# Moving the tensor engine's operands to multiples of 512 bytes

**Profile.** The page is one execution under the profiler, slowest core; times in us unless marked ns, Lnnn a source line. Parts: engine busy times, 40 slices in busy tenths (PEclk is TensorE's granted clock), DMA queues, the critical chain, the costliest instruction groups (busy, mean ns, idle before and its releaser), DMA issues.

```text
span 1213.9 us, 16206 instructions
## 1 busy us (share of the span) xinstructions
PE 1179.2 (97%) x5517; PEld 950.3 (78%) x5517; DVE 839.5 (69%) x1270; ACT 547.7 (45%) x890; POOL 521.8 (43%) x418
## 2 busy tenths in 40 slices
PE   6999999999999999999999999999999999999997
PEld 4777777678888778778788788978888888888886
DVE  6389977878768888888888788868433333342357
ACT  5536543875273343343343376651533433432530
POOL 1237875846256865865965843222003003003002
PEclk9999999999999999999999999999999999999999
DMA  8823521023032342333332200044333323323331
GB/s 235 263 70 122 166 77 53 1 74 109 28 120 89 97 129 91 105 116 103 104 105 103 86 1 1 1 174 104 105 104 87 115 94 87 121 86 94 115 104 69
DMA packets 126852, 118.62 MB, mean 98 GB/s; under 512 B 5773, under 2 KB 99530, under 8 KB 126794
## 3 DMA queue, kind: packets, MB, share of 16 engines
q1 hardware_dynamic: 126794, 117.86, 31.4%
HBM read 107.34 MB, written 10.50 MB: 97 GB/s over the span
## 4 chain that ended last, share of the span: by engine, by line
PE 81%; DVE 8%; POOL 5%; issue 3%; ACT 2%; DMA 1%; POOLq 0%; DVEq 0%; SPq 0%; ACTq 0%
PE g_bank L1765 14%; PE g_bank L1767 14%; PE g_bank L1766 14%; PE wide L1765 10%; PE wide L1767 10%; PE wide L1766 10%; PE g_bank L1940 3%; PE g_bank L1711 2%; POOL wlo L477 2%; POOL rows L898 1%; PE wide L1888 1%; DVE logit L1102 1%; DVE win L651 1%; DVE score L1028 1%; PE wide L1833 1%
## 5 line engine op out<-in xcount | busy, mean ns | idle before, releaser
L477 POOL TENSOR_TENSOR wlo<-wring,whi 128x1024 fp32r<-128x1024 f32 x93 | 228.6, 2458 | 185.9 <-ACT whi L1611 117.2
L1765 PE MATMUL g_bank<-xhi,whi 128*128 128x512 f32 (+1 forms) x736 | 286.9, 390 | 2.1 <-DVE xlo L717 1.5
L1611 ACT ACTIVATE whi<-wring 128x1024 fp32r<-128x1024 f32 x120 | 127.1, 1059 | 356.4 <-PE wide L1767 179.8
L1767 PE MATMUL g_bank<-xhi,wlo 128*128 128x512 f32 (+1 forms) x736 | 283.7, 385 | 0.0
L1766 PE MATMUL g_bank<-xlo,whi 128*128 128x512 f32 (+1 forms) x736 | 283.7, 385 | 0.0
L477 DVE TENSOR_TENSOR wlo<-wring,whi 128x1024 fp32r<-128x1024 f32 x65 | 83.6, 1287 | 193.8 <-ACT whi L1611 192.7
L1765 PE MATMUL wide<-whi,hhi 128*128 128x512 f32 x480 | 190.3, 396 | 0.2
L1766 PE MATMUL wide<-wlo,hhi 128*128 128x512 f32 x480 | 189.6, 395 | 0.0
L1767 PE MATMUL wide<-whi,hlo 128*128 128x512 f32 x480 | 189.6, 395 | 0.0
L1765 PEld LDWEIGHTS g_bank<-xhi,whi 128*128 128x128 f32 x736 | 138.3, 188 | 37.2 <-issue 4.8
L1767 PEld LDWEIGHTS g_bank<-xhi,wlo 128*128 128x128 f32 x736 | 138.3, 188 | 30.5
(11 more groups left out here) (267 smaller groups left out, 1975.1 us busy)
## 6 DMA issues: line engine op xcount, KB each, us to landing
wring<-in_w_up SPq DMA_DIRECT2D x64, 512.0 KB, 4.1
wring<-in_w_down SPq DMA_DIRECT2D x64, 512.0 KB, 3.7
wring<-in_w_in SPq DMA_DIRECT2D x26, 512.0 KB, 4.3
wring<-in_w_o SPq DMA_DIRECT2D x16, 512.0 KB, 4.8
rows<-in_x SPq DMA_DIRECT2D x8, 512.0 KB, 4.8
normalized_rows<-rows SPq DMA_DIRECT2D x8, 512.0 KB, 5.9
rows<-normalized_rows SPq DMA_DIRECT2D x4, 512.0 KB, 5.1
emb_stage<-normalized_rows SPq DMA_DIRECT2D x4, 512.0 KB, 4.7
```

The source lines that it names most:

```text
L477: eng.tensor_tensor(parts_of(name, lo_tile(name)), parts_of(name, wring[n % 4]), parts_of(name, hi_tile(name)).bitcast(F32), ALU.subtract) ...
L1611: nc.scalar.activation(whi[(R[("mlp", c, 0)] + j) % 2][:, :], wring[(first + j + 2) % 4][:, :], ACT.Copy)\
L1765: nc.tensor.matmul(out_ap, w_hi, m_hi, start=first, stop=False)
L1767: return nc.tensor.matmul(out_ap, w_lo, m_hi, start=False, stop=last)
```

**Timings so far.**

- median of 3 runs: 1216.28 us (1215.42 to 1216.48)
- span of the profiled execution: 1213.9 us
- matmuls in it: 5517
- busy: PE, DVE, ACT, POOL: 97%, 69%, 45%, 43%
- granted TensorE clock, mean: 0.998
- read from HBM, written: 107.34 MB, 10.50 MB

**Task.**

```python
x = layer_norm(x, emb_ln_g, emb_ln_b)
proj = x @ w_in                      # pool 512 | q 512 | c 128 | iq 512 | ik 64 | iw 8
pool_out = grouped(causal_multiscale_pool(u_pool)) * pool_scale
c = rms_norm(c, kv_norm_g)
o_lat = dsa_sparse_attention(q_lat, c, iq, ik, iw, rel_bias)   # top 256 keys, softmax, blocks of 128
mix = concat([pool_out, attn_out]) @ w_o
x = layer_norm(ALPHA * x + mix, ln1_g, ln1_b)
ff = square(relu(x @ w_up)) @ w_down                           # 1024 -> 4096 -> 1024
x = layer_norm(ALPHA * x + ff, ln2_g, ln2_b)
```

**Patch.** The arena starts at the next multiple of 512 bytes, its size becomes 116.5 KB, and the parts that lay at .25 KB move to .5 KB (`win`, which TensorE doesn't read, stays at 68.125). Fourteen small tables that lay behind the other tiles are allocated ahead of the arena. Every tile behind the arena up to the first small one therefore starts at a multiple of 512 as well. No instruction is added, removed or put in another order.

```diff
+LINE = 512
...
-        arena_at = -(-nc.sbuf_base // 32) * 32
-        sb("arena", [P, (arena_at - nc.sbuf_base + int(116.25 * KB)) // 4])
+        vecs = sb("vecs", [P, 21])
+        hist = sb("hist", [P, 4, HIST])
+        idx_w = sb("idx_w", [P, NB, HEADS])
...
+        exp_rec = sb("exp_rec", [P, 2, 4])
+        first_free = -(-nc.sbuf_base // 32) * 32
+        arena_at = -(-first_free // LINE) * LINE
+        sb("arena", [P, (arena_at - first_free + int(116.5 * KB)) // 4])
...
-        probs_hi = [part("probs_hi0", 0, [P, NB, 2, P], F32R), part("probs_hi1", 88.25, [P, NB, 2, P], F32R)]
+        probs_hi = [part("probs_hi0", 0, [P, NB, 2, P], F32R), part("probs_hi1", 88.5, [P, NB, 2, P], F32R)]
...
-        pooledT = part("pooledT", 72.25, [P, 2, CHUNK])
+        pooledT = part("pooledT", 72.5, [P, 2, CHUNK])
...
-        latT = part("latT", 112.25, [P, S])
-        v_part = [part(f"v_part{n}", kb, [P, D], F32R) for n, kb in enumerate((72, 76, 104.25, 108.25, 112.25))]
+        latT = part("latT", 112.5, [P, S])
+        v_part = [part(f"v_part{n}", kb, [P, D], F32R) for n, kb in enumerate((72, 76, 104.5, 108.5, 112.5))]
...
-        park_at = ((32, 36, 64, 68, 72, 76, 88.25, 92.25), (32, 36, 40, 44, 48, 52, 56, 60))
+        park_at = ((32, 36, 64, 68, 72, 76, 88.5, 92.5), (32, 36, 40, 44, 48, 52, 56, 60))
...
-        latT_hi = part("latT_hi", 80.25, [P, S], F32R)
+        latT_hi = part("latT_hi", 80.5, [P, S], F32R)
...
-        key_hi = part("key_hi", 96.25, [P, S], F32R)
+        key_hi = part("key_hi", 96.5, [P, S], F32R)
...
-        v_early = part("v_early", 76.25, [P, D], F32R)
+        v_early = part("v_early", 76.5, [P, D], F32R)
```

More of the change, by code:

```diff
@@ L181, in bank @@
             return g_bank[G[name] % 4]
-        arena_at = -(-nc.sbuf_base // 32) * 32
-        sb("arena", [P, (arena_at - nc.sbuf_base + int(116.25 * KB)) // 4])
+        vecs = sb("vecs", [P, 21])
+        hist = sb("hist", [P, 4, HIST])
+        idx_w = sb("idx_w", [P, NB, HEADS])
+        stats = sb("stats", [P, CB, 12])
+        mean_var = sb("mean_var", [P, 6 * CB, 2])
+        rstd = sb("rstd", [P, 6 * CB])
+        power = sb("power", [P, 1])
+        shift = sb("shift", [P, CB])
+        csum = sb("csum", [P, NB])
+        crstd = sb("crstd", [P, NB])
+        top8 = sb("top8", [P, 2, 8])
+        neg_max = sb("neg_max", [P, 2])
+        exp_sum = sb("exp_sum", [P, 2, 4])
+        exp_rec = sb("exp_rec", [P, 2, 4])
+        first_free = -(-nc.sbuf_base // 32) * 32
+        arena_at = -(-first_free // LINE) * LINE
+        sb("arena", [P, (arena_at - first_free + int(116.5 * KB)) // 4])
         def part(name, kb, shape, dt=F32):
@@ L191, in layer @@
         xlo = part("xlo", 16, [P, KT, CHUNK], F32R)
-        probs_hi = [part("probs_hi0", 0, [P, NB, 2, P], F32R), part("probs_hi1", 88.25, [P, NB, 2, P], F32R)]
-        probs_lo = [part("probs_lo0", 8, [P, NB, 2, P], F32R), part("probs_lo1", 96.25, [P, NB, 2, P], F32R)]
+        probs_hi = [part("probs_hi0", 0, [P, NB, 2, P], F32R), part("probs_hi1", 88.5, [P, NB, 2, P], F32R)]
+        probs_lo = [part("probs_lo0", 8, [P, NB, 2, P], F32R), part("probs_lo1", 96.5, [P, NB, 2, P], F32R)]
         logit = part("logit", 16, [P, 2, S])
@@ L213, in layer @@
         win = part("win", 68.125, [P, 2, HIST + CHUNK])
-        pooledT = part("pooledT", 72.25, [P, 2, CHUNK])
-        other0 = part("other0", 82.25, [P, 2, 2 * P])
-        rec_wide0 = part("rec_wide0", 86.25, [P, 2, 2 * P])
+        pooledT = part("pooledT", 72.5, [P, 2, CHUNK])
+        other0 = part("other0", 82.5, [P, 2, 2 * P])
+        rec_wide0 = part("rec_wide0", 86.5, [P, 2, 2 * P])
         wuv_raw = part("wuv_raw", 38, [P, HEADS * HD])
-        gains = part("gains", 104.25, [P, 2, D])
-        latT = part("latT", 112.25, [P, S])
-        v_part = [part(f"v_part{n}", kb, [P, D], F32R) for n, kb in enumerate((72, 76, 104.25, 108.25, 112.25))]
+        gains = part("gains", 104.5, [P, 2, D])
+        latT = part("latT", 112.5, [P, S])
+        v_part = [part(f"v_part{n}", kb, [P, D], F32R) for n, kb in enumerate((72, 76, 104.5, 108.5, 112.5))]
         relu_h = part("relu_h", 64, [P, 2, CHUNK])
@@ L230, in layer @@
         end_lo = [part(f"end_lo{u}", 16 + 4 * u, [P, D], F32R) for u in range(4)]
[L231 to L234, removed]
-        latT_hi = part("latT_hi", 80.25, [P, S], F32R)
-        work = part("work", 84.25, [P, S])
-        latT_lo = part("latT_lo", 84.25, [P, S], F32R)
-        pool_out0 = part("pool_out0", 88.25, [P, 4, CHUNK])
-        key_hi = part("key_hi", 96.25, [P, S], F32R)
-        key_lo = part("key_lo", 100.25, [P, S], F32R)
-        emb_rows_g = part("emb_rows_g", 88.25, [P, 2, D])
-        emb_stage = part("emb_stage", 96.25, [P, 2, D])
+        craw = part("craw", 76.5, [P, CB, LAT])
+        squares = part("squares", 78.5, [P, CB, LAT])
+        lat_val = part("lat_val", 78.5, [P, CB, LAT])
+        val = part("val", 80.5, [P, 2, CHUNK])
+        latT_hi = part("latT_hi", 80.5, [P, S], F32R)
+        work = part("work", 84.5, [P, S])
+        latT_lo = part("latT_lo", 84.5, [P, S], F32R)
+        pool_out0 = part("pool_out0", 88.5, [P, 4, CHUNK])
+        key_hi = part("key_hi", 96.5, [P, S], F32R)
+        key_lo = part("key_lo", 100.5, [P, S], F32R)
+        emb_rows_g = part("emb_rows_g", 88.5, [P, 2, D])
+        emb_stage = part("emb_stage", 96.5, [P, 2, D])
         def head_mask(m, k0, k1):
@@ L263, in layer @@
         poolw = sb("poolw", [P, 4, P])
-        vecs = sb("vecs", [P, 21])
         relb = sb("relb", [NBUCKET, HEADS])
@@ L267, in layer @@
         count = sb("count", [P, HIST])
[L268 to L280, removed]
         def pair_slot(tiles, v):
```

**Effect.** New time over old: 0.9836, so faster.

The changed kernel takes 1195.98 us, median of 4 runs (1195.35 to 1196.22), against 1215.85 (4 runs, 1215.19 to 1216.48) for the kernel before: a ratio of 0.9836, 95% interval 0.9822 to 0.985. The forecast was 1196.3.

What follows compares the result with a forecast made beforehand. PE bounds the kernel, busy 1179 of 1214 us. Gains of 24.7 us less 2.0, 1.1, 0.8 and 0.8 leave 20.0 off the 1213.9 span; with 2.4 for the median, 1196.3 us, range 1170 to 1217.

Steps and rivals of the forecast that it cites:

- The steps: 512-column matmuls in both feed-forward projections: start-to-start time falls from 0.2333 to 0.2267 us, 6.67 ns each; parked weights unchanged.
- half 1's feed-forward: Feed-forward of token half 1: 1392 matmuls at 6.67 ns each gain 9.3 us, all on the path.
- GpSimd's round: Feed-forward of half 0: GpSimd's 11.50 us of operations per group don't shrink; 2.0 us off 9.9, 7.9 left.
- Input projections: Input projections: 624 matmuls at 6.67 ns each gain 4.2 us, before deductions for waits.
- other waits: Input and output projections: remaining waits take 0.8 us off the gain, bounds 0 and 2.
- The 1.1: Input projections, half 1: of 1.4 us gained ahead of VectorE's latT_lo, only 0.36 has room, so 1.1 us waits.
- Output projections: Output projections, first half of their columns: 192 matmuls at 6.67 ns each gain 1.3 us.
- 256 columns: Some 500 matmuls of three passes and attention on v_keep may lose 0 to 2 ns each; 0.8 us taken off.
- Operands both at multiples of 128: Reason given for PE's matmuls: such pairs step 6.7 ns faster than pairs with one operand at 416.
- not the address: Rival: the ring's rewriting sets the slow step, or waits eat the gain; 1216 us, chance 0.14.
- Lower still: Rival: residue 0 also removes some or all of 10.6 ns per quick step; 1177 or 1159 us, chance 0.17.
- Slower: Rival: operands at the same residue collide in PE's two reads; +25 us, 1241 us, chance 0.09.

Runs made afterwards that it cites:

- The two last experiments: Changed kernel with GpSimd's row additions and emb_stage operations spread between its splits: 1196.25 us; the same with SP's first two output projection loads ahead of a store: 1191.84 us.
- the 28 bytes: Kernel before with only the arena's size corrected, so tiles behind it move from 416 to 384 past a multiple of 512: 1197.02 us.

**Why the prediction was right, and where it wasn't.**

**The steps** came out as forecast: 0.2267 in both projections, the parked ones unchanged. With the counts of the earlier trace rows that gave 9.3 us for half 1's feed-forward; it measured 9.15. The count was right, and so was the statement that all of it lies on the path: the window there has 0.41 us without PE.

**GpSimd's round** in half 0. The prediction held it at 11.50 us and so took 2.0 us off. The answer to the earlier trace rows, ACT's, POOL's and PE's timeline of the kernel after:

```profile
578.29 1.06 ACT L1612 ACTIVATE whi<-wring 128x1024 fp32r<-128x1024 f32 x1 [3.89 <-PE wide L1768]
...
586.90 2.85 POOL L478 TENSOR_TENSOR wlo<-wring,whi 128x1024 fp32r<-128x1024 f32 x1
...
589.81 0.50 PE L1766 MATMUL wide<-whi,hhi 128*128 128x512 f32 x1
```

And the largest of PEld's waits in the kernel after, from 312 to 690 us (us in all, times, longest; 2.5, 7, 0.6 before):

```profile
PEld wide L1766 <- POOL wlo L478: 3.1, 6, 0.6
```

578.29 to 589.81 is 11.52 us, while two units of PE are now 48 x 0.2267 = 10.88. From that half's first down matmul on, take the steps that are over 30 ns longer than the usual one (0.2333, now 0.2267): what they exceed it by went from 1.78 to 3.33 us, 1.55 lost, where 2.0 had been forecast. The stage gained 7.77 (forecast 7.9); the other 0.6 of its 9.9 went in small amounts, in usual steps of 0.2269 to 0.2271 and in those of 256 columns. The two last experiments show that this limit was real: with the operations spread the long steps exceed the usual one by 0.09 us in all, and the same stretch is 3.5 us shorter, so all of the 3.33 came from those rounds and not only what the change had added.

**Input projections**: forecast 4.2 less 1.1 for VectorE's latT_lo and part of 0.8 for other waits; measured 3.32. The 1.1 was the failed term. The working took VectorE's `latT_lo` as fixed in time, but it hangs on products of PE that become quicker too. VectorE's end and PE's start in the kernel after (timeline):

```profile
176.45 1.11 DVE L1126 TENSOR_TENSOR latT_lo<-latT,latT_hi 128x512 fp32r<-128x512 f32 x1
...
177.69 0.44 PE L1766 MATMUL g_bank<-wuv_hi,latT_hi 128*128 128x512 f32 x1
```

VectorE ends at 177.56. Counted from the half's first matmul (9.18 + 101.83 = 111.01 before, 9.83 + 100.12 = 109.95 after) its end moved from 68.59 to 67.61, nearly 1.0 us earlier. The room fell from 0.36 to 0.13 us, and the stretch gained 1.21 of its 1.44 us instead of 0.36.

**Output projections**: 1.10 us against 1.3. **256 columns**: the forecast had 0 to 2 ns lost per matmul. PE's timeline of the kernel after, first and last of 21:

```profile
318.10 0.28 PE L1767 MATMUL g_bank<-xlo,whi 128*128 128x256 f32 x1
...
320.50 0.28 PE L1766 MATMUL g_bank<-xhi,whi 128*128 128x256 f32 x1
```

20 steps in 2.40 us, 0.1200 against 0.1180 in the earlier trace rows, the upper bound. Over all 173 successive steps of this kind the means are 0.1195 and 0.1181, and those of the attention on `v_keep` stay at 0.1185 (0.1186 before). So only the 192 of the three passes lost 1.4 ns each, under 0.3 us, where 0.8 had been taken off; with the 128 on `v_keep` there were 320 such matmuls, not some 500. The attention of half 1 is 0.50 us longer for another reason: 0.33 of it arise at one product of `wuv_hi` for the values. PE starts it at 693.90, behind VectorE's `v_part` and 0.56 us after the one before it; in the kernel before the two lie 0.24 us apart (704.39 and 704.63). The start of the span lost 0.65 us, which no step of the prediction had either. The first matmul waits for the DMA of `vec_rows`; it started at 9.83 us in the kernel after, at 8.85 and 10.14 in the two kernels with GpSimd's work spread, none of which touches that DMA, so this looks like scatter.

**The sum.** Of the 24.7 us that the prediction starts from 4.4 were lost, where 4.7 had been taken off. But the start and the attention of half 1, 1.15 us together, had no term in it, and the input projections and the 256-column matmuls lost less than their terms. That the span comes within 0.3 us of the forecast is in part luck.

**The reason given was half right.** "Operands both at multiples of 128" covers all rows of the kernel before and is wrong as a rule: with 0 and 128 the steps are slow (1214.19 us, though the rule would have had that layout at 1196, too), and with 32 and 32 quick. The change gives both operands the same residue, and that is why the forecast of the step came true; as far as the rule goes, it was luck. The parked rows were quick because their operands differ by 0, and for one unit by 256. The rival "not the address" fell with the 28 bytes. "Lower still" fell: residue 0 steps at 0.2267 like 128, and reading half the bytes took 1.7 ns off the remainder, no more. "Slower" had equal places collide; it is the reverse. Its evidence, the keys' steps of 0.24 at equal places, wasn't one of place: they stay in the kernel after, at 117.48, 117.72, 117.96, 118.19 and 118.42 us in PE's timeline, a mean of 0.235 with all operands at 0. The keys' products hold 72 columns, and the group stands between transposes. An equal place is thus not enough everywhere; the matmuls of `latT` and `qlat` in half 1's attention keep 0.230 to 0.233 as well. Why is open.

**What to carry to other kernels.**

On a kernel that PE bounds, measure the step between starts of matmuls, line by line, and set it beside the addresses of both operands: here 28 bytes in an allocation's size were worth 20 us of 1216, and no instruction changed. Lay out all streamed and held tiles so that their starts differ by 0 or 256 bytes, the two differences that were quick here, and not so that they stand at a round number, and do it for every pass of an accumulation. Then measure the step again, since not every matmul with equal places was quick. When PE becomes quicker, look at once for what runs in order behind it: here a load that was queued behind another engine's work kept 4 us, and moving it gave them back.

**What the runs showed of the hardware.**

- A 512-column float32r matmul with weights of its own steps at 0.2267 us in the up and the down projection where the streamed and the held tiles' starts differ by 0 or 256 bytes, and at 0.2323 to 0.2335 where they differ by 32, 128 or 288. At 64 the up projection has 0.2333 and the down projection 0.2289 or 0.2333 for whole stretches of the same code. The granted clock is 1.00 in all of them. Why is not shown. The Trainium skill, SBUF — State Buffer, Who interferes with whom, lists two independent read ports of PE, one for each operand, and says that PE never waits on anyone; the steps here depend on both addresses together, so the trace doesn't agree with taking that as free of cost.
- With the weights of one of three passes at 32 the three together cost as much as if all were (a mean of 0.2333 us, where a mix would be 0.2289). In the up projection the longest step, 0.2394, is that of the matmul under which the odd weights are loaded; the one that holds them has 0.2284.
- The 256-column matmuls of `first_units` went the other way: a mean of 0.1181 us at a difference of 288 and 0.1195 at 0.
- Reading two bytes in four saves 1.7 ns of 226.7. The Trainium skill, TensorE: Matmul & The Clock Gate, Back-to-back issue gap, has a formula for what it calls the isolated gap between matmuls, by which 512 columns come to an estimated 215.8 ns; the shortest of the mean steps here, 225.0, doesn't reach it.
